# Handing the copies of a layer norm's sums to VectorE and putting the first gates ahead of its SiLUs

## The chip, the cores and the metric

One Trainium2 chip, all 8 cores. Each core runs the same program on one element of the batch, with no exchange between cores. The metric is the device time of the slowest core, in microseconds (us).

TensorE (PE) does the matmuls; its weight loads are PEld. ScalarE is ACT, VectorE is DVE, GpSimd is POOL, and SyncE (SP) only issues DMAs here. ACT, DVE and POOL each run their instructions in program order, so an instruction that waits on a semaphore holds everything behind it on its engine. POOL also issues the DMAs of the weights.

## The reference

An encoder block on x (8, 2048, 1024), float32. What matters for this case:

```python
a, b = jnp.split(conv_in, 2, axis=-1)
u = a * jax.nn.sigmoid(b)
u = depthwise_conv(u, conv_w[l], conv_b[l])               # 31 taps, 512 channels
u = jax.nn.silu(layernorm(u, conv_ln_w[l], conv_ln_b[l])) # over the 512 channels
y_b = u @ w_pw_conv[l]
gates = jax.nn.sigmoid(gate_logits + b_gate[l])           # gate_logits = h @ part of w_in
g_a, g_b = jnp.split(gates, 2, axis=-1)
x = x + (g_a * y_a + g_b * y_b) @ w_out[l]                # y_a: attention's projection
```

Ahead of it stand an RMS norm and three groups of dilated window attention; behind it an RMS norm and a SwiGLU feed-forward layer.

## The kernel before, in words

The kernel is written out by hand as one program for each engine; semaphores (`s_...`) order them. Activations lie transposed, channels on partitions and tokens along the free axis, 2048 tokens in four blocks of 512 (`tb`). The stages follow one another: projections and attention (three times), the two conv projections, the depthwise convolution, the layer norm, the merge (gates, attention's and convolution's projections, their sum), the output projection, and the feed-forward layer.

The convolution. A channel's taps are spread so that the convolution becomes, for each of 16 groups `k`, nine matmuls of 128x128 by 128x512 (L471) on the operand `U`. DVE writes the products `uph` (L873); SP moves them into `U` with four DMAs for each quarter `cc` (L295, semaphore `s_ud[cc]`), and groups 4cc to 4cc+3 need that quarter. Only DVE's last product (`s_u` 16) lets group 0 start, as its PSUM banks are used before. For each group ACT takes the result out with the bias (L683, `s_y`) and squares it (L687, `s_ysq`); a copy of it to bf16 (`ybf`, `s_ybf`) is made by POOL (L1040). Two groups later PE adds both up over the channels, one matmul into PSUM bank 6 (L476, of `ybf`) and one into bank 7 (L477, of `ysq`), semaphore `s_cst`. `ybf` and `ysq` have four slots.

In POOL's program the copies stand behind this: the DMA of the gate weights `wga` (L1031), a wait for all four `s_ud` (L1033), and the DMAs of `woa` (L1034) and `wpw` (L1035). Behind the copies stand the DMA of `wgb` (L1042, after the last convolution matmul, `s_cv` 16) and POOL's share of the layer norm.

The layer norm. DVE makes the mean (L878) and the variance (L880, L882); ACT makes the inverse deviation (`Ln` L689, `Exp` L691, semaphore `s_lr`). Then each group needs a subtraction and a multiplication: ten groups are DVE's (L884, L887, list `LN_DVE`, `s_mulv`), six are POOL's (L1045, L1048, list `LN_POOL`, `s_mulp`). ACT applies scale, bias and SiLU to each (L697, `s_uc`). SP moves each quarter of the result with four DMAs into `ucT` (L300, `s_uct`), 16 in all.

The merge. For token block 0 PE first runs `branch_a` for c = 0 to 7: eight matmuls for gate a (L485) into bank p and four for attention's projection (L488) into bank p+1, with p = 0, 2, 4, 6 in turn. From c = 4 a bank pair has to be free, which is `s_ta`, the count of DVE's `product_a` (L893); that needs ACT's `gate_a` (L707, Sigmoid, two slots of `ga_t`: gate u waits for product u-2). Then `branch_b` runs for c = 0 to 7 (L493 and L496); its first waits for `wgb`, `wpw`, all 16 DMAs of `ucT` and the fifth `product_a`. The sum `z` is POOL's (L1055).

Of the kernel before, what the change touches and what calls it, by code (L numbers as in the profile page):

```python
# [9 lines left out]
ALU = mybir.AluOpType  # L10
AF = mybir.ActivationFunctionType
# [8 lines left out]
V_N1W, V_N2W, V_QW, V_KW, V_BGA, V_BGB, V_CB, V_LW, V_LB, V_INVF, V_CW = 0, 8, 16, 17, 18, 26, 34, 50, 66, 82, 84  # L20
# [102 lines left out]
def build_program():  # L123
# [17 lines left out]
    vecs = es.enter_context(nc.sbuf_tensor("vecs_sb", [128, NV], F32))[:]  # L141
# [5 lines left out]
    def sem(name):  # L147
        return es.enter_context(nc.semaphore("s_" + name))

    def fv(off, n):  # L150
        return arena[:, off:off + n]

    def bv(off_words, n_elems):
        return arena[:, off_words:off_words + n_elems // 2].bitcast(BF16)
# [27 lines left out]
    yph = [fv(512 * i, 512) for i in range(16)]  # L182
    ysq = bv(8192, 2048).rearrange("p (a t) -> p a t", a=4)
    ybf = bv(9216, 2048).rearrange("p (a t) -> p a t", a=4)
    cmean, crstd = fv(10240, 512), fv(10752, 512)
    rs2 = fv(A_X2, 1024).rearrange("p (a t) -> p a t", a=2)
    ucph = bv(A_R2 + 4608, 8192).rearrange("p (g m) -> p g m", g=16)
# [33 lines left out]
    def tk(tb):  # L221
        return slice(tb * TB, (tb + 1) * TB)
# [5 lines left out]
    def key_columns(row, kind, r, b, d, dilated):  # L228
# [24 lines left out]
    s_ca, s_cb, s_sig, s_uz, s_u, s_wcv, s_cv, s_y, s_ysq, s_ybf, s_cst, s_mean, s_var, s_vln, s_lr, s_sub, s_subp, s_mulv, s_mulp, s_uc, s_uct = (  # L253
        sem("ca"), sem("cb"), sem("sig"), sem("uz"), sem("u"), sem("wcv"), sem("cv"), sem("y"), sem("ysq"), sem("ybf"), sem("cst"),
        sem("mean"), sem("var"), sem("vln"), sem("lr"), sem("sub"), sem("subp"), sem("mulv"), sem("mulp"), sem("uc"), sem("uct"))
# [9 lines left out]
    LN_POOL = [1, 4, 7, 9, 12, 14]  # L265
    LN_DVE = [i for i in range(16) if i not in LN_POOL]
# [335 lines left out]
    def act_program(e):  # L602
# [26 lines left out]
        for g in range(3):  # L629

            d = DIL[g]
            for i in range(32 + 2):
                if 0 <= i - 1 < 32:
                    k, u = i - 1, g * 32 + i - 1
# [4 lines left out]
                if 0 <= i - 2 < 32:  # L639
                    k, u = i - 2, g * 32 + i - 2  # L640
                    e.wait_ge(s_ss, u + 1)
                    if k >= 3:
                        e.wait_ge(s_qn, u - 2)
                    e.activation(out=rsk[:, k % 3, :].rearrange("p (r m) -> p r m", r=d), in_=residues(psb[4 + k % 2], d), func=AF.Ln,  # L644
                                 bias=eps_col, scale=1.0 / 64).then_inc(s_ln, 1)
# [4 lines left out]
            for n in range(STEP0[g], STEP0[g + 1]):  # L650
# [3 lines left out]
                if st["v"][-1] >= VSLOTS:  # L654
# [3 lines left out]
                             func=AF.Copy).then_inc(s_vt, 1)  # L658
                e.wait_ge(s_st, n + 1)
                if n >= 3:  # L660
                    e.wait_ge(s_pv, n - 2)
                e.activation(out=pT[:, n % 3, :, :, :], in_=ps_all[:, 1024 * (n % 2):1024 * (n % 2) + 1024].rearrange("p (h a t) -> p h a t", h=2, a=2),  # L662
                             func=AF.Exp, scale=0.125).then_inc(s_p, 1)
# [8 lines left out]
        for u in range(16):  # L672
            e.wait_ge(s_cb, u + 1)
            if u >= 2:
                e.wait_ge(s_u, u - 1)
            e.activation(out=rs2[:, u % 2, :].rearrange("p (f m) -> p f m", f=4), in_=residues(psb[4 + u % 4], 4),
                         func=AF.Sigmoid).then_inc(s_sig, 1)
# [11 lines left out]
        e.activation(out=crstd, in_=crstd, func=AF.Ln, bias=eps_col, scale=1.0).then_inc(s_vln, 1)  # L689
        e.wait_ge(s_vln, 1)  # L690
        e.activation(out=crstd, in_=crstd, func=AF.Exp, scale=-0.5).then_inc(s_lr, 1)  # L691
        for k in range(16):
            if k in LN_DVE:
                e.wait_ge(s_mulv, LN_DVE.index(k) + 1)
            else:
                e.wait_ge(s_mulp, LN_POOL.index(k) + 1)
            e.activation(out=ucph[:, k, :], in_=yph[k], func=AF.Silu, bias=vecs[:, V_LB + k:V_LB + k + 1],  # L697
                         scale=vecs[:, V_LW + k:V_LW + k + 1]).then_inc(s_uc, 1)

        def gate_a(tb, c, p):  # L700
            u = tb * 8 + c
            e.wait_ge(s_ga, u + 1)
            if u >= 10:
                e.wait_ge(s_z, u - 1)
            elif u >= 2:
                e.wait_ge(s_ta, u - 1)
            e.activation(out=ga_t[:, u % 2, :], in_=psb[p], func=AF.Sigmoid, bias=vecs[:, V_BGA + c:V_BGA + c + 1],  # L707
                         scale=1.0).then_inc(s_sa, 1)
# [26 lines left out]
            e.wait_ge(s_ln7, tb + 1)  # L735
            e.activation(out=rstd7[:, tb % 2, :], in_=rstd7[:, tb % 2, :], func=AF.Exp, scale=-0.5).then_inc(s_rstd7, 1)

        for c in range(8):
            gate_a(0, c, (0, 2, 4, 6)[c % 4])
        e.wait_ge(s_uct, 256)  # L740
        for c in range(8):
# [26 lines left out]
    def dve_program(e):  # L768
# [33 lines left out]
        for tb in range(NT):  # L802
            e.wait_ge(s_rstd, tb + 1)
            for c in range(8):
                e.scalar_tensor_tensor(out=hT[:, c, tk(tb)], in0=xall[c][:, tk(tb)], scalar=vecs[:, V_N1W + c:V_N1W + c + 1],  # L805
                                       in1=rstd1[:, tk(tb)], op0=ALU.mult, op1=ALU.mult).then_inc(s_h, 1)
        e.wait_ge(s_tabs, 2)
        for g in range(3):
# [17 lines left out]
            for k in range(32):  # L826
# [4 lines left out]
                if g > 0 and k == 16:  # L831
# [6 lines left out]
                                       in1=rsk[:, k % 3, :].rearrange("p (r m) -> p r m", r=d), op0=ALU.mult, op1=ALU.mult).then_inc(s_qn, 1)  # L838
# [24 lines left out]
        def taps(i):  # L863
            idb = id32.rearrange("p (o m) -> p o m", o=1).broadcast_to([128, 36, 32])
            cwb = vecs[:, V_CW + i * 36:V_CW + i * 36 + 36].rearrange("p (j o) -> p j o", o=1).broadcast_to([128, 36, 32])
            e.tensor_tensor(out=wconv[i].rearrange("p s (f m) -> p (s f) m", f=4), in0=idb, in1=cwb, op=ALU.mult).then_inc(s_wcv, 1)

        e.wait_ge(s_acc, 96)
        for u in range(16):
# [4 lines left out]
                            in1=rs2[:, par, :].rearrange("p (f m) -> p f m", f=4), op=ALU.mult).then_inc(s_u, 1)  # L874
            taps(u)

        e.wait_ge(s_cst, 16)
        e.tensor_scalar(out=cmean, in0=psb[6], scalar1=1.0 / 512, scalar2=None, op0=ALU.mult).then_inc(s_mean, 1)  # L878
        e.wait_ge(s_mean, 1)
        e.tensor_tensor(out=crstd, in0=cmean, in1=cmean, op=ALU.mult).then_inc(s_var, 1)  # L880
        e.wait_ge(s_var, 1)
        e.scalar_tensor_tensor(out=crstd, in0=psb[7], scalar=1.0 / 512, in1=crstd, op0=ALU.mult, op1=ALU.subtract).then_inc(s_var, 1)  # L882
        for i, k in enumerate(LN_DVE):
            e.tensor_tensor(out=yph[k], in0=yph[k], in1=cmean, op=ALU.subtract).then_inc(s_sub, 1)  # L884
            e.wait_ge(s_lr, 1)
            e.wait_ge(s_sub, i + 1)
            e.tensor_tensor(out=yph[k], in0=yph[k], in1=crstd, op=ALU.mult).then_inc(s_mulv, 1)  # L887

        def product_a(tb, c, p):
            u = tb * 8 + c  # L890
            e.wait_ge(s_ya, u + 1)
            e.wait_ge(s_sa, u + 1)
            e.tensor_tensor(out=ta0[:, c, :] if tb == 0 else ga_t[:, u % 2, :], in0=psb[p + 1], in1=ga_t[:, u % 2, :],  # L893
                            op=ALU.mult).then_inc(s_ta, 1)
# [30 lines left out]
                second_norm(norm, 6)  # L925
                second_norm(norm, 7)

        for c in range(8):
            product_a(0, c, (0, 2, 4, 6)[c % 4])
        for c in range(8):  # L930
            product_b(0, c, (0, 2, 4, 6)[c % 4])
# [40 lines left out]
    def pool_program(e):  # L972
# [60 lines left out]
            e.wait_ge(s_ud[cc], 64)  # L1033
        e.dma_start(out=woa.rearrange("p c k m -> p c (k m)"), in_=w_oa.rearrange("c p n -> p c n")).then_inc(s_woa, 16)  # L1034
        e.dma_start(out=wpw.rearrange("p c k m -> p c (k m)"), in_=w_pw.rearrange("c p n -> p c n")).then_inc(s_wpw, 16)  # L1035
        for k in range(16):
            e.wait_ge(s_y, k + 1)
            if k >= 4:
                e.wait_ge(s_cst, k - 3)
            e.tensor_copy(out=ybf[:, k % 4, :], in_=yph[k]).then_inc(s_ybf, 1)  # L1040
        e.wait_ge(s_cv, 16)
        e.dma_start(out=wgb.rearrange("p c k m -> p c (k m)"), in_=w_in_c[52:60].rearrange("c p n -> p c n")).then_inc(s_wgb, 16)  # L1042
        e.wait_ge(s_mean, 1)
# [5 lines left out]
        for u in range(32):  # L1049
            c, tb = u % 8, u // 8  # L1050
            e.wait_ge(s_ta, u + 1)
            e.wait_ge(s_tb, u + 1)
            if tb >= 2 and c == 0:
                e.wait_ge(s_op, 8 * (tb - 1))
            e.tensor_tensor(out=z2[:, tb % 2, c, :], in0=ta0[:, c, :] if tb == 0 else ga_t[:, u % 2, :], in1=gb_t[:, u % 2, :],  # L1055
                            op=ALU.add).then_inc(s_z, 1)
# [30 lines left out]
    with nc.Block() as block:  # L1087
        block.sync(sp_program)
        block.tensor(pe_program)
        block.scalar(act_program)  # L1090
        block.vector(dve_program)
        block.gpsimd(pool_program)
# [97 lines left out]
```

## Time and profile before

| | us |
|---|---|
| median of 3 runs | 1327.28 (1326.26 to 1461.65) |
| the profiled execution, its own time | 1329.25 |
| its span (slowest core, core 7) | 1327.5 |
| spans of the 8 cores | 1317.4 to 1327.5 |
| PE busy | 1205.3 (91%) |
| DVE, ACT, POOL busy | 513.5, 512.6, 230.1 |

PE is the engine to watch. A busy share of 91% leaves some 122 us of the span idle, and what matters is where these stand and what ended them. The profiled execution lies 2.0 us above the median of the runs. The highest of the three runs was disturbed and is not compared with.

### The profile page before, as it was taken

The page shows a single profiled execution, that of the slowest core. Times are in us where ns is not written, and L with a number is a line of the kernel's source. Part 1 is how long each engine was busy: PE and PEld are TensorE (multiplying, and loading weights), DVE is VectorE, ACT ScalarE, POOL GpSimd, SP SyncE. Part 2 cuts the span into 40 slices and gives each one's busy share as a digit, 9 for nine tenths or more (in the row PEclk, how much of TensorE's full clock was granted, in tenths as well). Part 3 has the DMA queues.
Part 4 walks back from the last instruction along what each step waited for, and adds up shares of the span by engine and source line. Part 5 has one row for each costly group of instructions (what it writes and reads, how often), then busy time and mean ns, then how long its engine had stood idle before and what let it go on. Part 6 is the DMA issues. An engine that isn't in the chain of part 4 may idle for free.

```text
span 1327.5 us, 20012 instructions; the slowest of 8 cores (1317.4 to 1327.5 us)
## 1 busy us (share of the span) xinstructions
PE 1205.3 (91%) x7208; PEld 585.2 (44%) x7208; DVE 513.5 (39%) x628; ACT 512.6 (39%) x755; POOL 230.1 (17%) x238
## 2 busy tenths in 40 slices
PE   2599999979998889693899989999999999999998
PEld 0144564446544654241344434444444444444444
DVE  3834323544445648307222333532223222232135
ACT  3588567955697381245323332331100111001110
POOL 0103400440004432026131212110000100001000
PEclk9799999989999889897899999999999999999999
DMA  9602502025112501545430010333210342203315
GB/s 260 138 17 53 84 11 46 20 49 81 33 32 49 81 1 33 95 64 98 156 64 0 1 64 0 96 60 68 32 32 1 59 69 32 32 0 64 48 56 198
DMA packets 37886, 79.00 MB, mean 60 GB/s; under 512 B 3744, under 2 KB 9888, under 8 KB 36256
## 3 DMA queue, kind: packets, MB, share of 16 engines
q0 software_dynamic: 19888, 37.53, 17.4%
q1 hardware_dynamic: 17904, 40.19, 11.2%
q8 instruction: 61, 1.00, 0.3%
q14 instruction: 33, 0.27, 0.1%
HBM read 93.22 MB, written 8.39 MB: 77 GB/s over the span
## 4 chain that ended last, share of the span: by engine, by line
PE 70%; ACT 7%; DMA 6%; issue 5%; DVE 5%; POOL 3%; SPq 2%; ACTq 0%; DVEq 0%; POOLq 0%
PE ps_all L596 11%; PE ps_all L578 11%; PE ps_all L581 11%; PE ps_all L370 5%; PE ps_all L493 4%; PE ps_all L544 4%; DMA arena<-arena 4%; PE ps_all L485 4%; PE ps_all L355 3%; DMA arena<-xT 3%; ACT arena L644 2%; PE ps_all L385 2%; PE ps_all L471 2%; ACT arena L647 2%; PE ps_all L496 2%
## 5 line engine op out<-in xcount | busy, mean ns | idle before, releaser
L355 PE MATMUL ps_all<-arena 128*128 128x512 bf16 x768 | 186.8, 388 | 12.8 <-DVE arena L805 12.7
L763 ACT ACTIVATE arena<-ps_all 128x512 f32<-128x512 f32 x88 | 52.5, 597 | 358.1 <-PE ps_all L578 358.0
L578 PE MATMUL ps_all<-arena 128*128 128x512 bf16 x704 | 167.3, 381 | 2.3 <-DVE arena L956 2.3
L581 PE MATMUL ps_all<-arena 128*128 128x512 bf16 x704 | 167.0, 380 | 0.0
L956 DVE TENSOR_TENSOR arena<-ps_all,arena 128x512 bf16<-128x512 f32 x88 | 60.8, 692 | 238.4 <-PE ps_all L581 237.1
L596 PE MATMUL ps_all<-arena 128*128 128x512 bf16 x704 | 152.4, 379 | 0.0
L355 PEld LDWEIGHTS ps_all<-arena 128*128 128x128 bf16 x768 | 75.8, 99 | 109.1 <-issue 23.0
L836 DVE SCALAR_TENSOR_TENSOR arena<-ps_all,vecs_sb,arena 128x512 bf16<-128x512 f32 x96 | 72.0, 750 | 103.8 <-ACT arena L647 103.5
L578 PEld LDWEIGHTS ps_all<-arena 128*128 128x128 bf16 x704 | 69.0, 98 | 86.1 <-issue 3.6
L581 PEld LDWEIGHTS ps_all<-arena 128*128 128x128 bf16 x704 | 69.2, 98 | 83.8 <-issue 1.4
L370 PE MATMUL ps_all<-arena 128*128 128x256 bf16 (+1 forms) x848 | 101.9, 281 | 4.5 <-ACT arena L657 4.5
L596 PEld LDWEIGHTS ps_all<-arena 128*128 128x128 bf16 x704 | 68.9, 98 | 83.1
L968 DVE TENSOR_TENSOR arena<-ps_all,arena 128x512 f32<-128x512 f32 x96 | 66.4, 692 | 85.3 <-PE ps_all L596 85.3
L662 ACT ACTIVATE arena<-ps_all 128x1024 bf16<-128x1024 f32 x80 | 81.8, 1023 | 33.3 <-PE ps_all L402 33.1
L975 POOL DMA_DIRECT2D arena<-w_fi x44 | 23.4, 537 | 388.8 <-PE ps_all L581 375.1
L852 DVE TENSOR_TENSOR arena<-ps_all,arena 128x512 f32<-128x512 f32 x64 | 67.0, 1090 | 55.0 <-PE ps_all L426 55.0
L485 PE MATMUL ps_all<-arena 128*128 128x512 bf16 x256 | 62.1, 387 | 25.1 <-DVE arena L893 24.0
L370 PEld LDWEIGHTS ps_all<-arena 128*128 128x128 bf16 (+1 forms) x848 | 78.3, 124 | 14.8 <-issue 5.7
L992 POOL TENSOR_TENSOR arena<-arena 128x512 f32<-128x512 bf16 x24 | 41.4, 1723 | 202.5 <-DMA arena<-arena 199.9
L1055 POOL TENSOR_TENSOR arena<-arena 128x512 bf16<-128x512 f32 x32 | 45.0, 1407 | 161.3 <-DVE arena L901 161.3
L638 ACT ACTIVATE arena<-ps_all 128x512 bf16<-128x512 f32 x96 | 57.2, 596 | 23.4 <-PE ps_all L355 19.1
L644 ACT ACTIVATE arena<-ps_all,cf_sb 128x512 f32<-128x512 f32 x96 | 65.4, 681 | 0.0
(110 smaller groups left out, 1383.6 us busy)
## 6 DMA issues: line engine op xcount, KB each, us to landing
arena<-w_fi POOLq DMA_DIRECT2D x44, 256.0 KB, 4.6
arena<-xT SPq DMA_DIRECT2D x8, 1024.0 KB, 26.2
arena<-w_in_c POOLq DMA_DIRECT2D x32, 256.0 KB, 12.1
outT<-arena SPq DMA_DIRECT2D x32, 256.0 KB, 2.3
arena<-arena SPq DMA_DIRECT2D x24, 256.0 KB, 7.0
arena<-xT SPq DMA_DIRECT2D x3, 2048.0 KB, 11.5
arena<-w_fo POOLq DMA_DIRECT2D x22, 256.0 KB, 10.2
arena<-arena SPq DMA_DIRECT2D x32, 128.0 KB, 3.0
```

The source lines that it names most:

```text
L355: mm = e.matmul(psb[i % 4], lhsT=wsl[:, j, kc, :], rhs=hT[:, kc, tk(tb)], start=(kc == 0), stop=(kc == 7))
L370: mm = e.matmul(psb[7][m0:m0 + nk, 256 * vi:256 * vi + 256], lhsT=keys, rhs=wv_view[:, kc, 256 * half:256 * half + 256], start=(kc == 0), ...
L485: mm = e.matmul(psb[p], lhsT=wga[:, c, kc, :], rhs=hT[:, kc, tk(tb)], start=(kc == 0), stop=(kc == 7))
L578: mm = e.matmul(GT, lhsT=wff[:, sg, kc, :], rhs=hT[:, kc, tk(tb)], start=(kc == 0), stop=(kc == 7))
L581: mm = e.matmul(UP, lhsT=wff[:, sg + 1, kc, :], rhs=hT[:, kc, tk(tb)], start=(kc == 0), stop=(kc == 7))
L596: mm = e.matmul(psb[4 + v % 4], lhsT=bv(A_W + fi * 512, 1024)[:, c * 128:(c + 1) * 128], rhs=aT[:, fi, tk(tb)], start=(fi == 0), stop=(fi ...
L644: e.activation(out=rsk[:, k % 3, :].rearrange("p (r m) -> p r m", r=d), in_=residues(psb[4 + k % 2], d), func=AF.Ln, bias=eps_col, scale=1 ...
L662: e.activation(out=pT[:, n % 3, :, :, :], in_=ps_all[:, 1024 * (n % 2):1024 * (n % 2) + 1024].rearrange("p (h a t) -> p h a t", h=2, a=2), ...
L836: e.scalar_tensor_tensor(out=T.rearrange("p (r m) -> p r m", r=d)[:, :, tb * w:(tb + 1) * w], in0=residues(psb[k % 4], d), scalar=vecs[:, ...
L852: e.tensor_tensor(out=tile, in0=num, in1=tile, op=ALU.add).then_inc(s_acc, 1)
L956: e.tensor_tensor(out=aT[:, fi, tk(tb)], in0=psb[2 * (u % 2) + 1], in1=sg_t[:, u % 2, :], op=ALU.mult).then_inc(s_a, 1)
L968: e.tensor_tensor(out=x1(c, tb), in0=psb[4 + v % 4], in1=x1(c, tb), op=ALU.add).then_inc(s_res, 1)
```

## The change

Three things move, and no arithmetic is added or dropped.

- The 16 copies to bf16 (`ybf`) leave POOL's program and stand in DVE's, with the same waits, ahead of the mean.
- On ACT, `gate_a(0, c)` for c = 0 to 3 stands ahead of the 16 SiLUs and no longer behind them. Gates 4 to 7 stay behind.
- On DVE, `product_a(0, 0)` to `product_a(0, 3)` stand within the ten pairs of the layer norm, behind the pairs i = 2, 4, 6 and 8 and no longer behind all of them. They use the banks 0, 2, 4, 6, as before.

```diff
@@ act_program
-        for k in range(16):
-            ...
-            e.activation(out=ucph[:, k, :], in_=yph[k], func=AF.Silu, ...).then_inc(s_uc, 1)
...
-        for c in range(8):
+        for c in range(4):
+            gate_a(0, c, 2 * c)
+        for k in range(16):
+            if k in LN_DVE:
+                e.wait_ge(s_mulv, LN_DVE.index(k) + 1)
+            else:
+                e.wait_ge(s_mulp, LN_POOL.index(k) + 1)
+            e.activation(out=ucph[:, k, :], in_=yph[k], func=AF.Silu, ...).then_inc(s_uc, 1)
+        for c in range(4, 8):
             gate_a(0, c, (0, 2, 4, 6)[c % 4])
@@ dve_program
+        for k in range(16):
+            e.wait_ge(s_y, k + 1)
+            if k >= 4:
+                e.wait_ge(s_cst, k - 3)
+            e.tensor_copy(out=ybf[:, k % 4, :], in_=yph[k]).then_inc(s_ybf, 1)
         e.wait_ge(s_cst, 16)
...
+        for i, k in enumerate(LN_DVE):
+            e.tensor_tensor(out=yph[k], in0=yph[k], in1=cmean, op=ALU.subtract).then_inc(s_sub, 1)
+            e.wait_ge(s_lr, 1)
+            e.wait_ge(s_sub, i + 1)
+            e.tensor_tensor(out=yph[k], in0=yph[k], in1=crstd, op=ALU.mult).then_inc(s_mulv, 1)
+            if i in (2, 4, 6, 8):
+                product_a(0, i // 2 - 1, i - 2)
+        for c in range(4, 8):
             product_a(0, c, (0, 2, 4, 6)[c % 4])
@@ pool_program
         e.dma_start(out=wpw..., in_=w_pw...).then_inc(s_wpw, 16)
-        for k in range(16):
-            e.wait_ge(s_y, k + 1)
-            if k >= 4:
-                e.wait_ge(s_cst, k - 3)
-            e.tensor_copy(out=ybf[:, k % 4, :], in_=yph[k]).then_inc(s_ybf, 1)
         e.wait_ge(s_cv, 16)
```

## Rows read from the trace of the kernel before

**Rows 1.** Waits of PE, 500 to 900 us: in total, times, longest.

```profile
PE ps_all L485 <- DVE arena L893: 24.0, 3, 23.0
PE ps_all L476 <- POOL arena L1040: 12.1, 2, 11.1
```

**Rows 2.** The chain that ended last, 550 to 571 us: start, us, what.

```profile
550.47 11.45 DMA arena<-arena
...
564.21 0.63 POOL arena L1040
...
565.09 0.58 PE ps_all L476
...
566.10 3.84 PE ps_all L471 x9
...
570.37 0.22 PE ps_all L477
570.58 1.95 PE ps_all L471 x9
```

**Rows 3.** Timeline of PE: start, us, line, tiles, count, idle before and its releaser.

```profile
547.96 6.00 PE L471 MATMUL ps_all<-arena 128*128 128x512 bf16 x27 [1.76 <-DVE arena L873]
```

**Rows 4.** Timeline of all engines, the end of the convolution.

```profile
599.61 0.63 ACT L687 ACTIVATE arena<-arena 128x512 bf16<-128x512 f32 x1
...
600.52 0.38 PE L476 MATMUL ps_all<-arena,cm_sb 128*128 128x512 bf16 x1 [0.98 <-POOL arena L1040]
```

**Rows 5.** Timeline of all engines, the layer norm, 601 to 640 us.

```profile
601.22 0.69 DVE L878 TENSOR_SCALAR arena<-ps_all 128x512 f32<-128x512 f32 x1 [52.14 <-PE ps_all L477]
...
605.70 0.63 ACT L691 ACTIVATE arena<-arena 128x512 f32<-128x512 f32 x1
...
607.27 1.28 ACT L697 ACT_TABLE_LOAD   x1 [0.94 <-DVE arena L887]
...
612.32 1.56 DVE L887 TENSOR_TENSOR arena<-arena 128x512 f32<-128x512 f32 x1
613.48 1.52 POOL L1048 TENSOR_TENSOR arena<-arena 128x512 f32<-128x512 f32 x1
613.81 1.75 DVE L884 TENSOR_TENSOR arena<-arena 128x512 f32<-128x512 f32 x1
...
619.00 1.56 DVE L887 TENSOR_TENSOR arena<-arena 128x512 f32<-128x512 f32 x1
...
627.86 3.63 ACT L697 ACTIVATE arena<-arena,vecs_sb 128x512 bf16<-128x512 f32 x5 [0.58 <-DVE arena L887]
...
634.43 3.57 PE L485 MATMUL ps_all<-arena 128*128 128x512 bf16 x8 [22.96 <-DVE arena L893]
```

**Rows 6.** Timeline of PE, the first matmuls of branch_b.

```profile
646.79 1.89 PE L493 MATMUL ps_all<-arena 128*128 128x512 bf16 x8
```

**Rows 7.** Lines L300 (two rows) and L1042 (one): issues and landing, us.

```profile
L300 SPq DMA_DIRECT2D arena<-arena x16: 542/590/610, 614.9 to 633.4; - x16
...
DMA to landing us min/median/max: 2.6/2.7/2.9
...
DMA to landing us min/median/max: 14.5/14.5/14.5
```

**Rows 8.** Timeline of POOL and DVE in attention, a DVE operand in PSUM.

```profile
112.80 1.42 POOL L992 TENSOR_TENSOR arena<-arena 128x512 f32<-128x512 bf16 x1
113.13 0.74 DVE L836 SCALAR_TENSOR_TENSOR arena<-ps_all,vecs_sb,arena 128x512 bf16<-128x512 f32 x1
```

**Rows 9.** Windows: length, PE, PEld, DVE, ACT, POOL busy, granted clock, DMA.

```profile
554.00:565.00 11.00, 0.00 (x0) 0.00 (x0) 0.00 (x0) 1.32 (x2) 2.54 (x4) 0.62 0.89 175
611.00:634.00 23.00, 0.47 (x3) 0.00 (x0) 19.13 (x17) 12.75 (x17) 13.44 (x9) 0.58 0.48 104
```

**Rows 10.** Groups by form, DVE: busy us, mean ns.

```profile
L782 DVE CAST arena<-arena 128x2048 int32<-128x2048 f32 x1 | 1.2, 1227 | 0.1
```

**Rows 11.** Waits of PE on core 2, 520 to 660 us.

```profile
PE ps_all L476 <- POOL arena L1040: 10.9, 2, 10.0
```

More of the change, by code:

```diff
@@ L691, in act_program @@
         e.activation(out=crstd, in_=crstd, func=AF.Exp, scale=-0.5).then_inc(s_lr, 1)
-        for k in range(16):
[L693 to L698, printed above, removed]
         def gate_a(tb, c, p):
@@ L736, in norm_factor @@
             e.activation(out=rstd7[:, tb % 2, :], in_=rstd7[:, tb % 2, :], func=AF.Exp, scale=-0.5).then_inc(s_rstd7, 1)
-        for c in range(8):
+        for c in range(4):
[5 more added lines that the diff above has]
+                e.wait_ge(s_mulp, LN_POOL.index(k) + 1)
+            e.activation(out=ucph[:, k, :], in_=yph[k], func=AF.Silu, bias=vecs[:, V_LB + k:V_LB + k + 1],
+                         scale=vecs[:, V_LW + k:V_LW + k + 1]).then_inc(s_uc, 1)
+        for c in range(4, 8):
             gate_a(0, c, (0, 2, 4, 6)[c % 4])
@@ L882, in dve_program @@
         e.scalar_tensor_tensor(out=crstd, in0=psb[7], scalar=1.0 / 512, in1=crstd, op0=ALU.mult, op1=ALU.subtract).then_inc(s_var, 1)
[L883 to L887, printed above, removed]
         def product_a(tb, c, p):
@@ L926, in merge_block @@
                 second_norm(norm, 7)
-        for c in range(8):
+        for i, k in enumerate(LN_DVE):
[6 more added lines that the diff above has]
+        for c in range(4, 8):
             product_a(0, c, (0, 2, 4, 6)[c % 4])
```

## The prediction

> **What bounds the kernel now.** I read the table of PE's waits first, as PE is busy for 91% of the span. Between 500 and 900 us two waits stand out: one of 23.0 us, ended by DVE's `product_a`, and one of 11.1 us, ended by POOL's copy to bf16 [rows 1]. Both lie in the stage that the change touches. The chain that ended last runs through both, so each is on the path, and the other cores have them too (core 2: 10.0 us for the shorter one [rows 11]), so the slowest core's gain is everyone's.
>
> The first wait. PE does the convolution's groups 0 to 2 from 547.96 to 553.96 [rows 3] and then wants the sums of group 0, which need POOL's copy. POOL stands at its wait for the last quarter of `U`, whose DMA takes 11.45 us, from 550.47 on; then it issues two weight DMAs and makes the first copy at 564.21. PE goes on at 565.09 [rows 2]. It does so at the lower clock: the mean granted clock over the idle stretch is 0.62 of 2.4 GHz, that is, it fell to 1.2 GHz within it [rows 9]. Group 3's nine matmuls take 3.84 us where the next nine take 1.95 [rows 2].
>
> The second wait. After `branch_a` for c = 0 to 3, PE stands from 611.5 to 634.43 [rows 5]: the first gate is behind 16 SiLUs on ACT, the first product behind ten pairs on DVE. Then four more rounds of `branch_a` fill the time until `branch_b` starts at 646.79 [rows 6].
>
> **Part 1, the copies.** Removed from the path: the 11.1 us. Also removed is the slow restart: 3.84 - 1.95 = 1.9 us for group 3, and the first pair of sums takes 1.01 us (565.09 to 566.10) where a pair at full clock takes two times 0.22, so 0.6 more [rows 2]. Together 11.1 + 2.5 = 13.6 us.
>
> Added: 16 copies on DVE, which idles for 52.14 us there [rows 5], so nothing is queued behind them but the mean, which waits for the last sums anyway. No row has a 128x512 copy on DVE. Bounds: a quarter of the 128x2048 cast of 1.23 us [rows 10], 0.31 us, and an uncontended 128x512 DVE operation, 0.69 us (L878 [rows 5]). I take 0.45, nearer to the cast. Neither end matters: a group takes PE 1.95 + 0.44 = 2.4 us, the sums come two groups later, and ACT's square, 0.63 us, runs beside the copy. At the end, where no lag is left, the square ends at 600.24 and PE went on at 600.52 [rows 4]; the copy can't beat the square, so I count zero there, and 0.1 lost if the copy takes 0.69. If the lag were gone, a copy would cost 0.45 for each of 16 groups, 7 us.
>
> What is late next: group 12 needs the last quarter of `U`. It has landed at 561.92 [rows 2]; PE reaches group 12 at 553.96 + 9 x 1.95 + 10 x 0.44 = 575.9, 14 us later. POOL's queue: `woa` and `wpw` are still issued just after 561.92. POOL is then free, and `wgb` leaves when group 15 is done, 13.6 us earlier than before, like everything behind it; it lands 14.5 us after its issue [rows 7], at some 601, and is wanted at 626 (below).
>
> **Part 2, within the layer norm.** I keep the old clock times here and subtract 13.6 at the end. ACT: the `Exp` ends at 606.33 and the SiLU table load takes 1.28 [rows 5]; now that load is Sigmoid's, and gates 0 and 1 are done by 609. Gate 2 waits for product 0, gate 3 for product 1, and all SiLUs are queued behind gate 3; that is the wait that the change adds.
>
> DVE: pair 2 ends with L887 at 613.88, pair 4 at 620.56. Within the stretch where POOL works too, DVE's operations take 1.56 and 1.75 us instead of 0.69: POOL's multiplication at 613.48 runs 1.52 to 615.00, and DVE's subtraction, begun at 613.81, ends at 615.56, half a microsecond behind it [rows 5]. The two engines take turns. A product has one operand in PSUM. The nearest row is L836, with one operand in PSUM, which took 0.74 us in the middle of a POOL operation (112.80 to 114.22) [rows 8], so it is not made to wait. Product 0 therefore fits in the time that DVE would have waited for POOL: it ends at 614.6, before 615.00, and costs nothing. The same for product 1, which ends at 621.3. Products 2 and 3 come when POOL is done: 0.65 each, 1.3 us on the end of the DVE loop, which covers: SiLU 15 starts at some 634. If products do take turns with POOL like the others, each costs 1.1 to 1.7, so product 1 ends up to 3.3 later; zero is the other end. I take zero, by rows 8.
>
> ACT again: gate 3 from 621.3, 0.7 us, to 622.0; the SiLU table load, 1.3, to 623.3; 16 SiLUs at 3.63 / 5 = 0.726 us [rows 5], 11.6, to 634.9. No SiLU waits for its group any more: the seventh group's multiplication was done before the first SiLU, and later groups come at 1.4 us or less from DVE, with the last at some 631.8. Before, the last SiLU ended at 631.5 (627.86 + 3.63). So ACT is 3.4 us later, a third table load among them.
>
> SP and PE: the last four DMAs of `ucT` are issued at 0.59 us each, the last started at 633.4, 1.9 after the last SiLU, and landed 2.7 later [rows 7]. That was hidden; now it isn't: 634.9 + 1.9 + 2.7 = 639.5. Beside it run the Sigmoid load, gate 4 and product 4 (1.3 + 0.7 + 0.7, to 637.7), which is earlier. PE's `branch_a` 4 to 7 starts as products 0 to 3 come, at 614.7, 621.4, 627.2 and 631; even at 5.2 us for a round at the lower clock the last ends by 637.6. So `branch_b` starts at 639.5 instead of 646.8: 7.3 us.
>
> The clock: between 611 and 634 the mean granted clock was 0.62 to 0.58 of full in idle stretches [rows 9]; in the new order PE works four short rounds there with gaps of 2 to 5 us. After 23 us of idling, the first eight matmuls took 3.57 where eight take 1.89 [rows 5, 6], 1.7 lost, and the restart of part 1 lost 2.5 with what came behind its first nine. Before, this fell in `branch_a`; now it falls in `branch_b` too. Bounds: 0 (the clock holds) to 2.5. I take 2.2, as the gap before `branch_b` is several us after sparse work. Sum: 7.3 - 2.2 = 5.1.
>
> **The sum.** 13.6 + 5.1 = 18.7 us. The profiled execution would go from 1329.25 to 1310.5; it lay 2.0 above the median, so the median goes from 1327.28 to 1308.6. All behind the merge moves up as a block: the residual's reads of x are issued behind `ucT` as before and wanted at some 710.
>
> **The rivals.** (a) The products take turns with POOL: 3.3 less, 1311.9. For it: every DVE operation there is stretched. Against: rows 8. (b) The clock holds in the sparse stretch: 1306.4. For it: PE is idle for only some 5 us at a time. Against: 11 us of idling were enough at 554. (c) The second part gives nothing, since the SiLU chain takes all: it decides when the last SiLU ends 5.1 us later than reckoned, 0.32 more for each, or gate 3 that much later: 1313.7. (d) Slower than before: the weight DMAs are issued by POOL, and DVE's copies hold them up. `wga` is in flight from 546.8, and `woa` and `wpw` follow in the very stretch where the copies now run. Suppose that nothing of POOL's queue moves until the copies end, at some 586 on the new clock. Four transfers, 6 MB, then share the engines; at 14.5 us for the 2 MB of `wgb` [rows 7] they need 44 us, and `woa` lands as late as 630 where `branch_a` wants it at 587. DVE wants the first product at 614.6 - 13.6 = 601.0 and would get it at 630 + 2.6 = 632.6: 32 late, less the 18.7, so slower by 13, 1340. It decides from `woa` landing at 617, 30 us after it is wanted. Against: the copies fill at most 0.69 of each 2.4 us. No row shows them together with such a transfer, as DVE idled there.
>
> The Trainium skill speaks for (d): SBUF — State Buffer, section "SBUF: two separate sides", its box on the "DVE blocks DMA" trap, says that an fp32 SBUF-to-SBUF copy on VectorE locks GpSimd out of the port through which it writes descriptors, and that a transfer issued there then waits until the copy ends. By it each descriptor write waits for one copy at most, which my sum would show as well under 1 us on transfers with 14 us to spare.
>
> **How the numbers follow.** The forecast 0.71; (a) 0.09; (b) 0.10; (c) 0.06; (d) 0.02; 0.02 for a gain above 26.5, for which I have no mechanism. The spread of undisturbed runs, about 4 us to each side, stands around each. The range goes from 1303 (b less its spread) to 1316 (c with most of it). 2% is 26.5 us, about what a measurement can tell from no change: faster by over 2% 0.02, within 0.96, slower 0.02.
>
> **What would show it.** No wait of PE before L476; the first nine of group 3 at 1.95; the copy's duration between 0.31 and 0.69; `woa` landed by 573. The mean starts 38.5 us (52.14 - 13.6) after DVE's last tap product, with copies between. Products 0 and 1 at 0.69, DVE's LN loop 1.3 longer, SiLUs back to back, 16 in 11.6. PE's wait ahead of `branch_b` ended by a DMA of L300, 3 to 5 us long; `branch_b` 38.3 us after the mean's start where it was 45.6. Wrong if products are stretched, if a weight DMA ends a wait of PE, or if the restart is at full clock.

## The result and the profile after

| | before | changed |
|---|---|---|
| profiled execution, its own time, us | 1329.25 | 1306.71 |
| its span, slowest core | 1327.5 (core 7) | 1304.8 (core 3) |
| first convolution matmul to the mean, median of the 8 cores (least to most) | 52.45 (51.9 to 53.5) | 39.50 (39.5 to 39.5) |
| the mean to `branch_b`'s first matmul | 45.45 (45.0 to 45.7) | 38.35 (38.2 to 38.4) |
| the mean to the output projection's first matmul | 108.75 | 103.90 |

The ratio of the times is 0.9861 (95% interval 0.9833 to 0.9890), 18.4 us of 1327.28: faster, and within 2%. The first five executions of the changed kernel took 1306.71, 1308.83, 1330.00, 1333.31 and 1514.50 us; in the last three some or all cores of one die ran at a lower clock, and every ratio in this document leaves such executions of either kernel out. The median of all five, 1330.00, lies outside the forecast range of 1303 to 1316; the first two lie in it. The kernel was run again for that reason (below): median 1309.02.

PE's waits in the changed kernel, as in [rows 1], 500 to 900 us (in total, times, longest):

```profile
PE ps_all L485 <- DVE arena L895: 8.5, 6, 3.1
PE ps_all L493 <- DMA arena<-arena: 6.2, 1, 6.2
...
PE ps_all L476 <- DVE arena L883: 1.0, 1, 1.0
```

The waits of 23.0 and 11.1 us are gone. The first has become four short ones, of 3.1, 2.2, 1.4 and 0.6 us, each ended by a product (L895; the row also counts two in later blocks), and one of 6.2 us ahead of `branch_b`, ended by the last DMA of `ucT`. Of the second, only the 1 us at the end of the convolution is left, now ended by VectorE's copy (L883).

The convolution on PE and DVE (timeline of core 3, which answers to [rows 3, 4]):

```profile
545.34 6.00 PE L471 MATMUL ps_all<-arena 128*128 128x512 bf16 x27 [1.76 <-DVE arena L875]
551.17 0.38 PE L476 MATMUL ps_all<-arena,cm_sb 128*128 128x512 bf16 x1
551.38 0.38 PE L477 MATMUL ps_all<-arena,cm_sb 128*128 128x512 bf16 x1
551.60 2.11 PE L471 MATMUL ps_all<-arena 128*128 128x512 bf16 x9
...
584.14 0.38 PE L476 MATMUL ps_all<-arena,cm_sb 128*128 128x512 bf16 x1 [1.03 <-DVE arena L883]
```

```profile
580.82 0.43 DVE L883 CAST arena<-arena 128x512 bf16<-128x512 f32 x1 [1.95 <-ACT arena L683]
583.20 0.69 DVE L883 CAST arena<-arena 128x512 bf16<-128x512 f32 x1 [1.95 <-PE ps_all L477]
584.84 0.69 DVE L885 TENSOR_SCALAR arena<-ps_all 128x512 f32<-128x512 f32 x1 [0.95 <-PE ps_all L477]
```

The sums of group 0 follow group 2 with no gap, and group 3 runs at full pace. Fifteen copies take 0.43 us. The sixteenth takes 0.69; beside it GpSimd issues `wgb`, from 582.78 to 583.65.

The layer norm (core 3, DVE, POOL and ACT, as [rows 5]):

```profile
595.93 1.57 DVE L934 TENSOR_TENSOR arena<-arena 128x512 f32<-128x512 f32 x1
597.41 0.68 DVE L895 TENSOR_TENSOR arena<-ps_all,arena 128x512 f32<-128x512 f32 x1
598.02 1.15 DVE L931 TENSOR_TENSOR arena<-arena 128x512 f32<-128x512 f32 x1
```

```profile
597.09 1.53 POOL L1052 TENSOR_TENSOR arena<-arena 128x512 f32<-128x512 f32 x1
```

```profile
604.87 0.69 ACT L700 ACTIVATE arena<-ps_all,vecs_sb 128x512 f32<-128x512 f32 x1 [5.99 <-DVE arena L895]
605.57 1.28 ACT L738 ACT_TABLE_LOAD   x1
606.87 11.43 ACT L738 ACTIVATE arena<-arena,vecs_sb 128x512 bf16<-128x512 f32 x16
```

Product 0 (L895) takes 0.68 us with GpSimd's operation around it; the subtraction behind it takes 1.15, not 1.75, and ends half a microsecond behind GpSimd's, at 599.17. So the product ran in time that DVE would have waited. The 16 SiLUs run without a gap.

PE's rounds within the layer norm and behind it (core 3, timeline), then the granted clock of three stretches (windows: length, busy times, clock, DMA):

```profile
598.24 3.53 PE L485 MATMUL ps_all<-arena 128*128 128x512 bf16 x8 [3.15 <-DVE arena L895]
...
604.92 3.38 PE L485 MATMUL ps_all<-arena 128*128 128x512 bf16 x8 [2.24 <-DVE arena L895]
...
610.73 1.89 PE L485 MATMUL ps_all<-arena 128*128 128x512 bf16 x8 [1.38 <-DVE arena L895]
...
614.13 1.89 PE L485 MATMUL ps_all<-arena 128*128 128x512 bf16 x8 [0.64 <-DVE arena L895]
615.85 1.03 PE L488 MATMUL ps_all<-arena 128*128 128x512 bf16 x4
623.06 3.57 PE L493 MATMUL ps_all<-arena 128*128 128x512 bf16 x8 [6.18 <-DMA arena<-arena]
626.42 1.91 PE L496 MATMUL ps_all<-arena 128*128 128x512 bf16 x4
628.13 2.35 PE L493 MATMUL ps_all<-arena 128*128 128x512 bf16 x8
```

```profile
551.00:565.00 14.00, 14.00 (x66) 6.28 (x65) 2.56 (x6) 7.92 (x12) 1.75 (x2) 1.00 0.94 174
565.00:582.00 17.00, 17.00 (x80) 7.68 (x79) 2.99 (x7) 9.24 (x14) 0.00 (x0) 1.00 0.60 99
...
623.00:628.00 5.00, 4.94 (x12) 1.80 (x13) 0.62 (x1) 0.69 (x1) 0.00 (x0) 0.50 0.95 338
```

The convolution now runs at 2.4 GHz throughout. `branch_b` starts at 1.2 GHz on every core, its first eight matmuls taking 3.57 us and not 1.89. On core 3 the first two rounds take 631.18 - 623.06 = 8.1 us where two at full clock take 5.2, so 2.9 us are lost. Core 3 lost the most: from `branch_b`'s first matmul to the output projection's the eight cores took 65.3 to 66.3 us where the kernel before took 63.3 on each, so 2.0 to 2.9 us are lost, 2.2 on the median core.

### The profile page after: what moved, and what is told of

The parts are those of the page before. It is cut to its first block, busy times and chain, and to the rows that moved or that the text cites. A ratio compares the mean times of both kernels' runs of the same rounds, so it can differ in the third digit from the quotient of the medians.

```text
span 1304.8 us, 20013 instructions; the slowest of 8 cores (1298.0 to 1304.8 us)
## 1 busy us (share of the span) xinstructions
PE 1203.6 (92%) x7208; PEld 584.4 (45%) x7208; DVE 519.3 (40%) x644; ACT 514.2 (39%) x756; POOL 220.2 (17%) x222
## 4 chain that ended last, share of the span: by engine, by line
PE 71%; ACT 7%; DMA 5%; DVE 5%; issue 5%; POOL 3%; SPq 2%; ACTq 0%; DVEq 0%; POOLq 0%
PE ps_all L596 12%; PE ps_all L578 11%; PE ps_all L581 11%; PE ps_all L370 5%; PE ps_all L493 4%; PE ps_all L544 4%; PE ps_all L485 3%; DMA arena<-arena 3%; PE ps_all L355 3%; DMA arena<-xT 2%; ACT arena L644 2%; PE ps_all L471 2%; PE ps_all L385 2%; PE ps_all L496 2%; ACT arena L647 2%
## 5 line engine op out<-in xcount | busy, mean ns | idle before, releaser
L355 PE MATMUL ps_all<-arena 128*128 128x512 bf16 x768 | 185.5, 386 | 14.0 <-DVE arena L807 13.8
L578 PE MATMUL ps_all<-arena 128*128 128x512 bf16 x704 | 166.3, 379 | 2.3 <-DVE arena L965 2.3
L581 PE MATMUL ps_all<-arena 128*128 128x512 bf16 x704 | 166.3, 379 | 0.0
L596 PE MATMUL ps_all<-arena 128*128 128x512 bf16 x704 | 152.4, 379 | 0.0
L370 PEld LDWEIGHTS ps_all<-arena 128*128 128x128 bf16 (+1 forms) x848 | 78.3, 124 | 14.9 <-issue 5.9
L1001 POOL TENSOR_TENSOR arena<-arena 128x512 f32<-128x512 bf16 x24 | 41.4, 1726 | 201.6 <-DMA arena<-arena 199.1
L485 PE MATMUL ps_all<-arena 128*128 128x512 bf16 x256 | 63.6, 393 | 9.5 <-DVE arena L895 8.5
L493 PE MATMUL ps_all<-arena 128*128 128x512 bf16 x256 | 62.6, 389 | 6.2 <-DMA arena<-arena 6.2
L638 ACT ACTIVATE arena<-ps_all 128x512 bf16<-128x512 f32 x96 | 57.3, 597 | 22.3 <-PE ps_all L355 18.4
## 6 DMA issues: line engine op xcount, KB each, us to landing
arena<-w_in_c POOLq DMA_DIRECT2D x32, 256.0 KB, 11.5
arena<-xT SPq DMA_DIRECT2D x3, 2048.0 KB, 11.5
```

The costliest lines, as they stand in the source:

```text
L355: mm = e.matmul(psb[i % 4], lhsT=wsl[:, j, kc, :], rhs=hT[:, kc, tk(tb)], start=(kc == 0), stop=(kc == 7))
L370: mm = e.matmul(psb[7][m0:m0 + nk, 256 * vi:256 * vi + 256], lhsT=keys, rhs=wv_view[:, kc, 256 * half:256 * half + 256], start=(kc == 0), ...
L485: mm = e.matmul(psb[p], lhsT=wga[:, c, kc, :], rhs=hT[:, kc, tk(tb)], start=(kc == 0), stop=(kc == 7))
L493: mm = e.matmul(psb[p], lhsT=wgb[:, c, kc, :], rhs=hT[:, kc, tk(tb)], start=(kc == 0), stop=(kc == 7))
L578: mm = e.matmul(GT, lhsT=wff[:, sg, kc, :], rhs=hT[:, kc, tk(tb)], start=(kc == 0), stop=(kc == 7))
L581: mm = e.matmul(UP, lhsT=wff[:, sg + 1, kc, :], rhs=hT[:, kc, tk(tb)], start=(kc == 0), stop=(kc == 7))
```

## The experiments

All stretches are medians of the 8 cores in one profiled execution each, in us. Ratios are against the kernel before, run on the same chip beside each group.

| kernel | first conv matmul to mean | mean to `branch_b` | mean to output projection | ratio of times (95%) |
|---|---|---|---|---|
| changed, first runs | 39.50 | 38.35 | 103.90 | 0.9861 (0.9833 to 0.9890) |
| changed, again | 39.50 | 38.30 | 103.50 | 0.9864 (0.9846 to 0.9881) |
| copies alone | 39.50 | 46.20 | 109.50 | 0.9908 (0.9894 to 0.9923) |
| gates alone | 52.25 | 38.30 | 104.40 | 0.9949 (0.9929 to 0.9969) |
| four copies first, on POOL | 40.70 | 45.85 | 109.25 | 0.9898 (0.9883 to 0.9913) |
| port load | 39.90 | 38.30 | 103.50 | 0.9852 (0.9836 to 0.9869) |
| repeats | 39.50 | 38.50 | 101.80 | 0.9836 (0.9823 to 0.9849) |
| layer norm all on DVE | 39.50 | 35.50 | 100.75 | 0.9832 (0.9819 to 0.9845) |
| two gates early | 39.50 | 41.20 | 104.50 | 0.9860 (0.9847 to 0.9873) |
| all on DVE, four repeats | 39.50 | 35.50 | 100.35 | 0.9826 (0.9813 to 0.9839) |
| all on DVE, five repeats | 39.50 | 35.50 | 98.85 | 0.9819 (0.9803 to 0.9835) |
| tail on two queues | 39.50 | 35.95 | 100.80 | 0.9844 (0.9829 to 0.9860) |

**The changed kernel again.**

> The changed kernel once more, unaltered, beside the others of this group. Theory and prediction alike: 1307 to 1309 us against 1327 of the kernel before, a ratio of 0.985 to 0.987, with the first convolution matmul to the mean 39.5 us and the mean to branch_b 38.3 us on every core. Rival: the median of 1330 us of its first five executions is the kernel's own, and comes again.

Median 1309.02 us (1307.82 to 1309.88, four runs), before 1327.99. The rival falls: none of the four executions came near 1330. In this trace two cores had a shorter gap ahead of `branch_b`, 4.1 and 4.25 us, and its first eight matmuls took 3.2 and 3.4 us there, and 3.57 on the other six.

**Each half alone.** The copies alone are the kernel before with this:

```diff
@@ dve_program, ahead of the mean
+        for k in range(16):
+            ...
+            e.tensor_copy(out=ybf[:, k % 4, :], in_=yph[k]).then_inc(s_ybf, 1)
@@ pool_program: the same loop is taken out
```

> The kernel before with the 16 copies moved to VectorE and nothing else. Theory: the wait of 11.1 us ahead of the first sums and the restart at 1.2 GHz behind it go, so the stretch from the first convolution matmul to the mean falls from 51.9 to 53.5 us to 39.5, and the time by 13.7 us. The rest of the layer norm stays at 45.2 to 45.7 us from the mean to branch_b. Rival: what is won ahead of the layer norm is lost behind it, the time falls by less than 9 us and the stretch from the mean to branch_b grows.

> The changed kernel with the copies back on GpSimd at their old place, so that the gates and products alone are changed. Theory: the wait of 10 to 11 us ahead of the first sums is there again; from the mean to branch_b 38.2 us, with 2.9 us lost to the slow restart behind it; the time falls by 4.4 us against the kernel before. Rival: the gates only pay if the copies are moved too (the weights of branch_a come too late otherwise): no gain.

The copies alone gave 12.2 us of 1327.28 (10.2 to 14.1), the gates alone 6.8 (4.1 to 9.4), together 19.0, where both gave 18.4. In the stages: 12.95 us ahead of the mean for the first, 4.35 from the mean to the output projection for the second. Both rivals fall, and the halves add up within the intervals. With the copies alone the stretch behind the mean grew by 0.75 us; the cores spread by 1.6 there. The growth lies in the slow restart behind PE's wait of 22.96 us: on core 0 the first round of `branch_a` behind it took 5.1 us, and 4.2 before. Why it lasted longer is not shown.

**Queue or engine.** The copies stay on GpSimd, but not behind its wait:

```diff
@@ pool_program, of the kernel before
         e.dma_start(out=wga..., ...).then_inc(s_wga, 16)
+        for k in range(4):
+            e.wait_ge(s_y, k + 1)
+            e.tensor_copy(out=ybf[:, k % 4, :], in_=yph[k]).then_inc(s_ybf, 1)
         for cc in range(4):
             e.wait_ge(s_ud[cc], 64)
...
-        for k in range(16):
+        for k in range(4, 16):
...
```

> The kernel before with the copies left on GpSimd, but the first four ahead of its wait for the four quarters of U and the DMAs of woa and wpw, and the other twelve at their old place. Theory: the cause was the place in GpSimd's queue, not the engine: the gain is that of the copies on VectorE, 13 to 13.7 us, and the first convolution matmul to the mean takes 39 to 40 us. Rival: GpSimd is the slower engine for it, 0.61 us a copy, and the stretch stays over 42 us.

It gave 13.5 us (11.5 to 15.5), as much as VectorE's copies. POOL's timeline, core 1:

```profile
546.87 0.60 POOL L1034 CAST arena<-arena 128x512 bf16<-128x512 f32 x1 [3.27 <-ACT arena L683]
...
553.12 0.61 POOL L1034 CAST arena<-arena 128x512 bf16<-128x512 f32 x1 [1.76 <-ACT arena L683]
558.33 0.89 POOL L1037 DMA_DIRECT2D arena<-w_oa  x1 [4.59 <-DMA arena<-arena]
559.20 0.88 POOL L1038 DMA_DIRECT2D arena<-w_pw  x1
560.08 1.73 POOL L1042 CAST arena<-arena 128x512 bf16<-128x512 f32 x3
```

The first copy comes at 546.87 and not behind the DMA wait. The fifth, due at 555.5 (2.38 us behind the fourth), stands behind the rest of that wait and two DMA issues until 560.08, and PE waited 1.6 us for it. Over the cores this stretch took 40.0 to 41.4 us, and its median, 40.7, is 1.2 above that with VectorE's copies and above the 39 to 40 expected. The rival, over 42, falls. The cause of the wait in [rows 1, 2] was the copy's place behind a wait, not the engine's speed.

**Copies against DMA issues.** Rival (d) at a higher load: behind each of VectorE's 16 copies stands a larger one.

```diff
             e.tensor_copy(out=ybf[:, k % 4, :], in_=yph[k]).then_inc(s_ybf, 1)
+            e.wait_ge(s_pad, k)
+            e.tensor_copy(out=fv(12288, 2048), in_=fv(A_HT, 2048)).then_inc(s_pad, 1)
+        e.wait_ge(s_pad, 16)
```

> The changed kernel with one more fp32 SBUF-to-SBUF copy of 128x2048 on VectorE behind each of the 16 copies, into memory that is free there: VectorE is busy with such copies for 1.66 of each 2.38 us, not 0.43. The output does not use them. Theory: the transfers that GpSimd has issued land as before (wga 16.8 us after its issue, woa 10.2, wpw 14.4, each within 3 us), as their descriptors are written at the issue; the issues and the last copy are stretched by up to 1.3 us, and the time rises by 0 to 3 us against the changed kernel. Rival, the copies hold the transfers up: woa lands over 20 us after its issue, and PE waits for it ahead of branch_a.

The issues on POOL (engine, line, operation, idle before), core 7:

```profile
543.00 0.96 POOL L1044 DMA_DIRECT2D arena<-w_in_c  x1 [33.23 <-PE ps_all L457]
558.59 1.74 POOL L1047 DMA_DIRECT2D arena<-w_oa  x1 [14.62 <-DMA arena<-arena]
560.32 0.88 POOL L1048 DMA_DIRECT2D arena<-w_pw  x1
```

```profile
558.63 1.22 DVE L886 COPY arena<-arena 128x2048 f32<-128x2048 f32 x1
560.66 0.79 DVE L884 CAST arena<-arena 128x512 bf16<-128x512 f32 x1 [0.81 <-ACT arena L684]
```

An issue that begins beside a 1.22 us copy takes 1.74 us where it takes 0.88 alone, and a copy beside an issue takes 0.79, not 0.43. The landings do not move: 16.7, 10.7, 14.0 and 15.3 us for `wga`, `woa`, `wpw` and `wgb`, against 16.5, 10.8, 14.9 and 14.7 on core 3 of the changed kernel (17.7, 10.9, 15.1 and 16.2 on its core 7). No wait of PE was ended by a weight DMA, and the ratio, 0.9852, is that of the changed kernel within the intervals. Rival (d) falls even at nearly four times the load (1.65 us of copies in each 2.38, not 0.43). The box of the Trainium skill that the prediction cites (SBUF — State Buffer, "SBUF: two separate sides") says that while VectorE runs an fp32 SBUF-to-SBUF copy, GpSimd is locked out of the port through which it writes descriptors. The trace agrees in the length of the issue, the 1.74 us above; no transfer that was already issued landed late here.

**The clock.** PE's gaps within the layer norm are filled:

```diff
         def branch_a(tb, c, p):
+            if tb == 0:
+                for r in range((0, 0, 0, 1, 1, 1, 0, 2)[c]):
+                    ...   (the same 8 and 4 matmuls into the same banks)
```

> The changed kernel with matmuls of branch_a done again ahead of their semaphore, to fill PE's gaps within the layer norm: rounds 3, 4 and 5 once more, round 7 twice more, with the same result. Theory: the clock is 2.4 GHz when branch_b starts, its first eight matmuls take 1.89 us and not 3.57, and the stretch from the mean to the second block's first matmul falls by 2.9 us, with the wait for the last DMA of ucT unchanged at its place. Rival: branch_b's slow start is not the clock (fresh weights, bank conflicts), and nothing is gained.

```profile
620.17 1.03 PE L494 MATMUL ps_all<-arena 128*128 128x512 bf16 x4
622.24 1.89 PE L499 MATMUL ps_all<-arena 128*128 128x512 bf16 x8 [1.04 <-DMA arena<-arena]
```

(PE's timeline, core 1.) After a gap of 1.0 to 1.6 us, not 6.2, `branch_b` started at full clock on all eight cores, at its old place (38.5; 38.2 to 38.8 over the cores). From its first matmul to the output projection's it took 63.3 us on every core, as in the kernel before, so all that the restart had cost was won back. From the mean on that is 2.1 us and not the 2.9 expected, as 2.9 was core 3's loss and the median core's was 2.2. The rival falls: the same matmuls on the same banks and weights ran at full pace. The slow start is the clock.

**GpSimd's share of the layer norm.** One line, `LN_POOL = []`.

> The changed kernel with all 16 groups of the layer norm on VectorE and none on GpSimd. Theory: the two engines take turns at each operation, a pair of both costing 3.34 us of VectorE's time where a pair of VectorE alone costs 1.40; 16 pairs alone and four products take 22.4 + 2.6 us against the 24.5 us of ten pairs with turns and products, so the last multiplication is about level, product 1 comes 7 us earlier, the SiLUs end 3 us earlier, branch_b starts 3 us earlier. Rival: GpSimd's help is real, and without it the SiLUs end later than 33.5 us after the mean's start.

```profile
592.11 0.69 DVE L931 TENSOR_TENSOR arena<-arena 128x512 f32<-128x512 f32 x1
592.90 0.69 DVE L934 TENSOR_TENSOR arena<-arena 128x512 f32<-128x512 f32 x1
593.51 0.68 DVE L931 TENSOR_TENSOR arena<-arena 128x512 f32<-128x512 f32 x1
```

(DVE's timeline, core 1.) Without GpSimd, each operation takes 0.69 us; 16 pairs and four products end 29.7 us after the mean (586.22 to 615.90) where ten pairs and four products ended at 30.5. Product 1 comes 7.2 us earlier, so the first SiLU starts at 14.9 and not 22.0, the last ends at 30.6 and not 33.4, and `branch_b` starts 2.85 us earlier. The rival falls: in this order of the program GpSimd's six groups were of negative worth. In the kernel before, where the SiLUs did not wait for a product, it was not tried.

**How many gates early.** Two and not four: gates and products 2 and 3 go back behind the SiLUs.

> The changed kernel with two gates and two products early, and the other six behind the SiLUs. Theory: the SiLUs are released by gate 1 and follow VectorE's pace as in the kernel before, ending 30.3 us after the mean's start and not 33.5; PE has rounds 6 and 7 left, which run beside the last DMAs of ucT but end at 38 to 41 us; the time is within 2 us of the changed kernel. Rival: the later rounds cost all that the early end of the SiLUs gives and more, slower by over 3 us.

The SiLUs end at 30.3, 3.1 us earlier than with four, but `branch_b` starts 2.85 us later, straight behind round 7. The slow restart now falls in rounds 6 and 7 of `branch_a`, and `branch_b` runs at full clock. From the mean to the output projection that is 0.6 us longer (104.5 against 103.9), and in the time nothing (0.9860 and 0.9861). The rival, over 3 us slower, falls.

**Both together.**

> The kernel with all 16 groups on VectorE, and round 7 of branch_a done four times more so that PE is busy until ucT lands. Theory: both gains add up, 3 us from the earlier SiLUs and 2.9 us from the clock, 5 to 6 us faster than the changed kernel. Rival: the one takes the other's place, 3 us or less.

> As the kernel with all 16 groups on VectorE and four repeats of round 7, with five repeats, so that PE's gap ahead of branch_b is under 1 us and not 2.6. Theory: the clock then stays at 2.4 GHz, branch_b's first eight matmuls take 1.89 us on every core and not 3.57, and the time falls by 1.5 to 2 us more, to 1301.5. Rival: the slow start of branch_b has nothing to do with the gap, its first matmuls take 3.57 again and the time stays at 1303.5.

With four repeats the stage fell by 3.55 us (103.90 to 100.35) and the time by 4.6 to 5.0 (ratios 0.9861 and 0.9864 to 0.9826), short of the 5 to 6 expected: in the stage the repeats brought 0.4 us (100.75 to 100.35) and not 2.9. PE's last gap was 2.6 to 2.85 us, and `branch_b` still started slowly on five cores (3.35 to 3.57 us for eight matmuls) and at 1.89 on three. The gap's length does not tell the five from the three: 2.58 to 2.71 us on the former, 2.61, 2.63 and 2.85 on the latter. With five repeats the gap is under 0.5 us and all eight show 1.89:

```profile
614.12 1.89 PE L499 MATMUL ps_all<-arena 128*128 128x512 bf16 x8 [0.45 <-DMA arena<-arena]
```

(Core 4.) The fifth repeat gained 1.5 us in the stage, as expected. In the time it can't be told from four (ratios 0.9819 and 0.9826, medians 1303.22 and 1303.47 us), so the 1.5 to 2 us expected there are not shown.

**The tail of `ucT`.** Of the last four DMAs, ScalarE issues two, behind its last SiLU.

> As the kernel with all 16 groups on VectorE and four repeats, with two of the last four DMAs of ucT issued by ScalarE, beside SyncE's two. Theory: the four issues in a row are 1.9 us of the stretch from the last SiLU to branch_b; in pairs they take 0.6, so branch_b starts 1.2 us earlier, 34.3 us after the mean and not 35.5, and PE's gap ahead of it falls to 1.4 us, by which the clock may hold. Rival: ScalarE's issues delay gates 4 to 7 so that product 4 comes last: no gain or a loss of 1 us.

The theory fell. ScalarE's two issues took 0.64 and 0.67 to 0.89 us, and its DMAs landed 3.0 us (the first) and 4.0 to 4.8 us (the second) after their issue, where SyncE's last four took 2.5 to 2.9 before; SyncE's second beside them took 3.0 to 3.5. `branch_b` starts 0.45 us later, on all eight cores 0.2 us behind the landing of ScalarE's second DMA. The loss is within the 1 us of the rival, but not by its cause: product 4 came 1.5 to 1.8 us later than with four repeats, behind those issues, and had still ended 0.6 us or more before `branch_b` began. On core 0:

```profile
614.08 1.29 DVE L904 TENSOR_TENSOR arena<-ps_all,arena 128x512 f32<-128x512 f32 x2 [4.77 <-ACT arena L706]
615.42 3.55 PE L499 MATMUL ps_all<-arena 128*128 128x512 bf16 x8 [2.98 <-DVE arena L904]
```

The row puts the wait down to VectorE. But `branch_b`'s first round needs only the first of these two products, which had ended at 614.77; the DMA landed at 615.17.

## Why the prediction was right, and where it missed

**What bounds the kernel.** Right. Both waits were on the path: each half alone moved the time.

**Part 1: forecast 13.6 us.** This is the term of the sum that was mis-sized, by the step "so the slowest core's gain is everyone's". Core 7, where it was worked out, went from 53.3 to 39.5, 13.8. The median core had a shorter wait and gained 12.95 (12.4 to 14.0 over the cores), so for the eight cores the term was 0.65 too large. The mechanism held: the wait ahead of the first sums is gone and group 3 runs at full pace. The copy, 0.45, took 0.43. The last copy was counted at no loss; it took 0.69 beside the issue of `wgb`, and its wait was 1.03 where it had been 0.98.

**Part 2: forecast 7.3 us for `branch_b`'s start.** It came 38.35 us after the mean (forecast 38.3), 7.1 earlier. Products 0 and 1 cost nothing in DVE's loop, as rows 8 had it, so (a) falls. The last SiLU ended at 33.4, forecast 33.7.

**The restart: forecast 2.2 us.** It cost 2.2 on the median core, and 2.9 on core 3, above the prediction's upper bound of 2.5. The number held by some luck, as the way to it did not: the prediction let `branch_a`'s last round run slowly until as late as 637.6, 36.4 us after the mean, and looked for a gap of 3 to 5 us behind it. Rounds 6 and 7 ran at full clock, so PE was done at 32.0 and stood 6.2 us. (b) falls, as the clock was 0.50 at `branch_b`'s start. Part 2 came to 4.85 us (108.75 to 103.90), forecast 5.1.

**The sum.** 12.95 + 4.85 = 17.8 us in the stages, 18.4 (14.6 to 22.2) in the time, forecast 18.7. The profiled execution fell by 22.5 us. That is more, because its slowest core began the convolution at 545.3 where it was 548.0 before, and took 615.4 us from the output projection's first matmul to the end where it was 617.4, both in stages that the change does not touch. (c) falls with the gates alone, which gain 6.8 us.

**The range: the step that failed.** The prediction said that the spread of undisturbed runs, "about 4 us to each side, stands around each", and put longer executions at nothing, with no reason given, although one of the three of the kernel before had taken 1461.65 us. Three of the first five executions took 1330.00 to 1514.50 us, so the median of the five, 1330.00, lies 14 us above the range. The four later ones took 1307.82 to 1309.88. What brings the long executions about is open; the kernel before has them too (1522.63 us in one of seven beside those four), so nothing here ties them to the change.

## What to carry to other kernels

Look for what stands ahead of an instruction in its engine's queue before giving it to another engine: a copy behind a DMA wait that it doesn't need cost 11 us, and moving four copies up was worth as much as moving sixteen away. Where two engines take turns, measure the helper's worth by taking it away. When a long wait is broken up, price the wait that is next (here the tail of `ucT`, 4.6 us that had been hidden) and the restart behind it.

## What the runs showed of the hardware

- Beside GpSimd's fp32 operations of 1.5 to 1.7 us VectorE's took 1.56 and 1.75 us and not 0.69, but 0.68 with one operand in PSUM; 16 groups on VectorE alone ended earlier (29.7 us after the mean) than ten beside six (30.5).
- After gaps of 1.0 to 1.6 us behind full rounds PE's next eight matmuls took 1.89 us on all cores; after 2.6 to 2.85 us, 1.89 on three cores and 3.35 to 3.57 on five; after 6.2 to 6.4 us in the changed kernel, 3.57 on all. The length alone does not decide it: with the tail on two queues one core kept 1.89 after 3.57 us.
- A weight DMA's issue on GpSimd beside a 1.22 us VectorE copy took 1.74 us, not 0.88; its landing did not change (10.7 us, and 10.8 and 10.9 without).
- Two 128 KB DMAs issued by ScalarE beside SyncE's landed 3.0 and 4.0 to 4.8 us after their issue, and SyncE's second 3.0 to 3.5; four by SyncE alone took 2.5 to 2.9.
